# A streaming-encoder block on eight cores: last two hidden portions of the last token group summed together, a split last tile, bias by broadcast, and input-side weights in rows of 4 KB

**Trace summary.** One profiled execution on the slowest core, in us unless ns is written; L12 is line 12 of the kernel. 1 busy time (PEld: TensorE's weight loads), 2 busy tenths in 40 slices (PEclk: granted clock), 3 DMA queues, 4 the chain that ended last, 5 costly groups with the idle time before them and its releaser, 6 DMA issues.

```text
span 719.0 us, 11073 instructions; the slowest of 8 cores (709.9 to 719.0 us)
## 1 busy us (share of the span) xinstructions
PE 685.2 (95%) x3694; PEld 316.7 (44%) x3694; DVE 312.3 (43%) x372; ACT 181.9 (25%) x297; POOL 93.0 (13%) x216
## 2 busy tenths in 40 slices
PE   3979988999999999999999999999999999999994
PEld 1534533544444544444444444444444444444441
DVE  3447354446455445433333333233433333335657
ACT  4332553383363242011010100101010101013333
POOL 3211332222212311100100000100010000001112
PEclk9998999999999999999999999999999999999998
DMA  8978887086169644392540000630015300002224
GB/s 192 174 209 151 124 205 121 8 201 129 45 120 167 110 58 91 78 166 50 94 82 1 1 1 0 118 59 1 0 21 98 59 0 1 1 1 89 88 118 175
DMA packets 51286, 61.26 MB, mean 85 GB/s; under 512 B 32001, under 2 KB 42369, under 8 KB 50082
## 3 DMA queue, kind: packets, MB, share of 16 engines
q1 hardware_dynamic: 46482, 36.97, 21.8%
q0 software_dynamic: 4752, 23.60, 18.9%
HBM read 66.29 MB, written 10.52 MB: 107 GB/s over the span
## 4 chain that ended last, share of the span: by engine, by line
PE 82%; DMA 10%; DVE 2%; issue 2%; POOL 1%; SPq 1%; ACT 1%; POOLq 0%; DVEq 0%; ACTq 0%
PE psall L573 42%; PE psall L586 20%; PE psall L555 6%; PE psall L511 4%; DMA arena<-x 3%; PE psall L453 3%; PE psall L498 3%; DMA h_scratch<-arena 3%; DMA arena<-w_in 2%; PE psall L477 2%; DMA arena<-arena 2%; PE psall L526 1%; ACT arena L689 1%; POOL arena L330 1%; SPq L247 1%
## 5 line engine op out<-in xcount | busy, mean ns | idle before, releaser
L573 PE MATMUL psall<-arena 128*128 128x512 bf16 x1408 | 316.9, 379 | 0.3 <-ACT arena L766 0.3
L573 PEld LDWEIGHTS psall<-arena 128*128 128x128 bf16 x1408 | 137.6, 98 | 166.3 <-issue 0.8
L586 PE MATMUL psall<-arena 128*128 128x512 bf16 x704 | 164.8, 379 | 1.2 <-DVE arena L935 1.2
L929 DVE TENSOR_TENSOR arena<-arena,psall 128x512 bf16<-128x512 f32 x88 | 60.5, 687 | 191.8 <-PE psall L573 183.8
L935 DVE TENSOR_TENSOR arena<-arena,psall 128x1024 f32<-128x1024 f32 x80 | 97.6, 1221 | 87.9 <-PE psall L586 87.8
L766 ACT ACTIVATE arena<-psall 128x512 f32<-128x512 f32 x88 | 52.2, 595 | 325.6 <-PE psall L573 325.5
L586 PEld LDWEIGHTS psall<-arena 128*128 128x128 bf16 x704 | 68.7, 98 | 85.0 <-issue 2.6
L689 ACT ACTIVATE arena<-arena 128x1024 bf16<-128x1024 f32 (+1 forms) x49 | 51.8, 1056 | 101.0 <-DVE arena L935 47.1
L326 POOL TENSOR_SCALAR arena<-arena 128x1 f32<-128x1 f32 (+1 forms) x81 | 22.2, 275 | 290.8 <-ACT arena L689 215.5
L453 PE MATMUL psall<-arena 128*128 128x512 bf16 x256 | 57.2, 379 | 0.0
L555 PE MATMUL psall<-arena 128*128 128x512 bf16 x256 | 55.9, 379 | 0.0
(11 more groups left out here) (59 smaller groups left out, 277.0 us busy)
## 6 DMA issues: line engine op xcount, KB each, us to landing
arena<-h_scratch SPq DMA_DIRECT2D x32, 270.0 KB, 8.3
arena<-x SPq DMA_DIRECT2D x16, 512.0 KB, 9.9
y<-arena SPq DMA_DIRECT2D x16, 512.0 KB, 2.6
arena<-w_gate POOLq DMA_DIRECT2D x9, 512.0 KB, 7.7
arena<-w_up POOLq DMA_DIRECT2D x9, 512.0 KB, 10.7
arena<-w_in POOLq DMA_DIRECT2D x3, 1024.0 KB, 19.9
arena<-w_down POOLq DMA_DIRECT2D x3, 1024.0 KB, 7.6
arena<-w_down POOLq DMA_DIRECT2D x2, 1280.0 KB, 17.3
```

The source lines that it names most:

```text
L573: ins = pe.matmul(bank(bk), lhsT=wt[:, 1024 * c + 128 * dc:1024 * c + 128 * dc + 128], rhs=hnT[g][:, dc, :], start=(dc == 0), stop=(dc == 7))
L586: ins = pe.matmul(bank(bk + hf), lhsT=actT[ui % 2][:, c, 128 * j:128 * j + 128], rhs=wdb[p % 2][:, 1024 * c + 512 * hf:1024 * c + 512 * hf ...
L929: dve.tensor_tensor(out=actT[ui % 2][:, c, :], in0=sl[m % 2], in1=bank(PU_BANKS[m % 2]), op=ALU.mult).then_inc(s["v_act"], 1)
```

**Starting point.**

| what | value |
|---|---|
| median of 3 runs | 719.96 us |
| the profiled execution's own time | 720.55 us |
| its span (slowest core, core 4) | 719.0 us |
| spans of the 8 cores | 709.9 to 719.0 us |
| TensorE matmul busy | 685.2 us, 95% of the span |
| VectorE, ScalarE, GpSimd busy | 312.3, 181.9, 93.0 us |
| mean of a residual add, 128x1024 (L935) | 1221 ns |
| mean of a square, mostly 128x1024 (L689) | 1056 ns |
| median from issue to landing, w_in, 1024 KB in SBUF | 19.9 us |
| median from issue to landing, x, 512 KB | 9.9 us |

**Computes.**

```python
h = x
xn = rms_norm(h, norm1_g)
z = einsum('bsd,de->bse', xn, w_in)                   # 1024 -> 2048
y_a = gmlp_spatial_gating(z[..., :1024], ...)         # u * (W_s LN(v) + b_s), blocks of 128
y_b = conformer_conv_module(z[..., 1024:], ...)       # GLU, causal conv of 31 taps, LN, SiLU
h = h + einsum('bse,ed->bsd', concatenate([y_a, y_b]), w_out)
h = h + swiglu(rms_norm(h, norm2_g), w_gate, w_up, w_down)   # hidden size 2816
y = rms_norm(h, final_norm_g)
```

**Modification.** Five things are changed.

- The hidden portions 3 and 4 of the last token group become the last two units, and their down projections (4 + 4 chunks) are summed in PSUM in one go, after all gate and up products.
- The last tile is handled in halves: its adds, squares, scaling and store, the last half by ScalarE and its own DMA queue.
- The spatial gate's bias is loaded as one row early on and spread over the partitions by a matmul and a copy on ScalarE; the spatial weights (wst) are loaded early too.
- In the first three groups, the first transpose of the next group goes ahead of the second half of the convolution's loads on SyncE's queue.
- w_in and w_out are stored in DRAM as slabs of 128 rows of 4 KB; before, a partition's rows were up to 16 KB (w_in) and 32 KB (w_out) in one piece.

Core of the diff:

```diff
 HEAD = 2
-UNITS = [(p, g) for p in range(NP) for g in range(NG)]
+
+UNITS = [(p, g) for p in range(NP - 2) for g in range(NG)] + [(p, g) for p in (NP - 2, NP - 1) for g in range(NG - 1)]
+UNITS += [(NP - 2, NG - 1), (NP - 1, NG - 1)]
 NU = len(UNITS)
+CHUNKS = [sum(PORTIONS[p] for p, _ in UNITS[:ui]) for ui in range(NU + 1)]
+FINAL = 4 * (NU - 5)
+LAST = [(NU - 2, c) for c in range(PORTIONS[NP - 2])] + [(NU - 1, c) for c in range(PORTIONS[NP - 1])]
...
     xh_d = din("xh", [HALO, D])
-    win_d = din("w_in", [128, 4 * 4096])
-    wout_d = din("w_out", [128, 8 * D])
+    win_d = din("w_in", [16, 128, 1024])
+    wout_d = din("w_out", [8, 128, D])
...
             load_x_first(1)
+            sp.dma_start(out=bsrow[0:1, :], in_=bsb_d[0:1, :]).then_inc(s["d_bs"], 16)
...
+            sp.dma_start(out=wstf[:], in_=wst_d.rearrange("p (h i) -> p h i", h=4)).then_inc(s["d_wst"], 16)
...
             sp.wait_ge(s["d_wb0"], 16)
-            sp.dma_start(out=wstf[:], in_=wst_d.rearrange("p (h i) -> p h i", h=4)).then_inc(s["d_wst"], 16)
...
-            sp.dma_start(out=bsb[:], in_=bsb_d.rearrange("p (h i) -> p h i", h=4)).then_inc(s["d_bsb"], 16)
...
                 store_h(g, 3)
-                if g == NG - 1:
-                    transpose_tile(1 + NT + 3)
+                transpose_tile(1 + NT + 3 if g == NG - 1 else tile_of(4 * g + 4))
                 load_hs(g, 1)
                 if g < NG - 1:
-                    for j in range(4):
+                    for j in range(1, 4):
...
-            for t in range(NT):
+            for t in range(NT - 1):
                 sp.wait_ge(s["v_out"], t + 1)
                 sp.dma_start(out=y_v[:, t, :], in_=ot[t % 4][:]).then_inc(s[f"d_y{t % 4}"], 16)
+            sp.wait_ge(s["v_out"], NT)
+            sp.dma_start(out=y_v[:, NT - 1, 0:512], in_=ot[3][:, 0:512]).then_inc(s["d_y3"], 16)
             for i in range(4):
                 sp.wait_ge(s[f"d_y{i}"], 16 * (NT // 4))
+            sp.wait_ge(s["d_yh"], 16)
...
+
+            def y_rsqrt_last():
+
+                gp.wait_ge(s["a_sq3"], NT)
+                gp.wait_ge(s["a_lh"], 1)
+                i = n_eps[0] % 2
+                gp.tensor_scalar(out=eps[i], in0=ss3[:, NT - 1:NT], scalar1=ss3h, scalar2=RMS_EPS, op0=ALU.add,
+                                 op1=ALU.add).then_inc(s["g_eps"], 1)
+                n_eps[0] += 1
+                gp.wait_ge(s["g_eps"], n_eps[0])
+                gp.tensor_tensor(out=r3[:, NT - 1:NT], in0=eps[i], in1=half, op=ALU.pow).then_inc(s["g_r3"], 1)
...
                 lo, hi = 4096 * q + lo, 4096 * q + hi
-                gp.dma_start(out=win_f[:, lo:hi], in_=win_d[:, lo:hi]).then_inc(s[done], 16)
+                gp.dma_start(out=win_f[:, lo:hi].rearrange("p (c n) -> p c n", n=1024),
+                             in_=win_d[lo // 1024:hi // 1024].rearrange("c p n -> p c n")).then_inc(s[done], 16)
...
                         gp.wait_ge(s[f"d_hs{hf}"], 64)
-                    gp.dma_start(out=wout_f[:], in_=wout_d).then_inc(s["d_wout"], 16)
+                    gp.dma_start(out=wout, in_=wout_d.rearrange("c p n -> p c n")).then_inc(s["d_wout"], 16)
...
                 load_down(p)
-            for t in range(NT):
+            for t in range(NT - 1):
                 y_rsqrt(t)
+            y_rsqrt_last()
...
+            def down_last(j):
+
+                bk = PD_BANKS[j % 2]
+                wait_bank(bk, bk + 1)
+                for hf in range(2):
+                    for i, (ui, c) in enumerate(LAST):
+                        p = UNITS[ui][0]
+                        if j == 0 and hf == 0:
+                            pe.wait_ge(s[f"d_wd_{p % 2}"], 16 * load_count(p))
+                            pe.wait_ge(s["v_act"], CHUNKS[ui] + c + 1)
+                        ins = pe.matmul(bank(bk + hf), lhsT=actT[ui % 2][:, c, 128 * j:128 * j + 128],
+                                        rhs=wdb[p % 2][:, 1024 * c + 512 * hf:1024 * c + 512 * hf + 512],
+                                        start=(i == 0), stop=(i == len(LAST) - 1))
+                    if j == 3 and hf == 0:
+                        ins.then_inc(s["p_lh"], 1)
+                ins.then_inc(s["p_dn"], 1)
+                held[bk] = held[bk + 1] = (s["v_acc"], 4 * (NU - 2) + j + 1)
...
+
+            pe.wait_ge(s["d_bs"], 16)
+            pe.matmul(bank(6), lhsT=ones[0:1, :], rhs=bsrow[0:1, :], start=True, stop=True).then_inc(s["p_bs"], 1)
+            held[6] = (s["a_bs"], 1)
...
                     gate_up(ui, c)
-                    if c < 4:
+                    if c < 4 and ui < NU - 1:
                         down(ui - 1, c)
             for j in range(4):
-                down(NU - 1, j)
+                down_last(j)
...
             def y_square(t):
-                act.wait_ge(s["v_acc"], 4 * (NU - NG) + t + 1)
-                square(xres[:, t, :], 128, ss3[:, t:t + 1], "a_sq3", t + 1)
+                if t < NT - 1:
+                    act.wait_ge(s["v_acc"], FINAL + t + 1)
+                    square(xres[:, t, :], 128, ss3[:, t:t + 1], "a_sq3", t + 1)
+                else:
+                    act.wait_ge(s["v_lh"], 1)
+                    square(xres[:, t, 0:512], 128, ss3[:, t:t + 1], "a_sq3", t + 1)
+                    act.wait_ge(s["v_acc"], FINAL + t + 1)
+                    square(xres[:, t, 512:1024], 128, ss3h, "a_lh", 1)
...
             x_square(0)
+            act.wait_ge(s["p_bs"], 1)
+            act.copy(out=bsb, in_=bank(6).rearrange("p (h i) -> p h i", h=4)).then_inc(s["a_bs"], 1)
...
                     silu(ui, c)
-                    if c < 4 and ui - 1 >= NU - NG:
-                        y_square(4 * (ui - 1 - NU + NG) + c)
+                    if c < 4 and NU - 5 <= ui - 1 < NU - 2:
+                        y_square(4 * (ui - 1 - NU + 5) + c)
             for j in range(4):
                 y_square(NT - 4 + j)
+            act.wait_ge(s["v_og"], 1)
+            act.wait_ge(s["g_r3"], NT)
+            act.activation(out=ot[3][:, 512:1024], in_=ot[3][:, 512:1024], func=AF.Identity,
+                           scale=r3[:, NT - 1:NT]).then_inc(s["a_oh"], 1)
+            act.wait_ge(s["a_oh"], 1)
+            act.dma_start(out=y_v[:, NT - 1, 512:1024], in_=ot[3][:, 512:1024]).then_inc(s["d_yh"], 16)
...
+
+            def accumulate_last(j):
+                t, bk = NT - 4 + j, PD_BANKS[j % 2]
+                if j == 3:
+                    dve.wait_ge(s["p_lh"], 1)
+                    dve.tensor_tensor(out=xres[:, t, 0:512], in0=xres[:, t, 0:512], in1=bank(bk), op=ALU.add).then_inc(
+                        s["v_lh"], 1)
+                    dve.wait_ge(s["p_dn"], 4 * (NU - 2) + j + 1)
+                    dve.tensor_tensor(out=xres[:, t, 512:1024], in0=xres[:, t, 512:1024], in1=bank(bk + 1),
+                                      op=ALU.add).then_inc(s["v_acc"], 1)
+                else:
+                    dve.wait_ge(s["p_dn"], 4 * (NU - 2) + j + 1)
+                    dve.tensor_tensor(out=xres[:, t, :], in0=xres[:, t, :], in1=bank(bk, 1024), op=ALU.add).then_inc(
+                        s["v_acc"], 1)
+
+            def output_last():
+
+                t = NT - 1
+                dve.wait_ge(s["d_y3"], 16 * (t // 4))
+                dve.wait_ge(s["v_lh"], 1)
+                dve.wait_ge(s["v_acc"], FINAL + NT)
+                for hf in (1, 0):
+                    dve.tensor_tensor(out=ot[3][:, 512 * hf:512 * hf + 512], in0=xres[:, t, 512 * hf:512 * hf + 512],
+                                      in1=g3row[:, 512 * hf:512 * hf + 512], op=ALU.mult).then_inc(s["v_og"], 1)
+                output(NT - 2)
+                dve.wait_ge(s["g_r3"], NT)
+                dve.wait_ge(s["v_og"], 2)
+                dve.tensor_scalar(out=ot[3][:, 0:512], in0=ot[3][:, 0:512], scalar1=r3[:, t:t + 1], scalar2=1.0,
+                                  op0=ALU.mult, op1=ALU.mult).then_inc(s["v_out"], 1)
...
                     dve.wait_ge(s["p_rs"], 1)
-                    dve.wait_ge(s["d_bsb"], 16)
+                    dve.wait_ge(s["a_bs"], 1)
...
                     multiply(ui, c)
-                    if c < 4:
+                    if c < 4 and ui < NU - 1:
                         accumulate(ui - 1, c)
-                        t = 4 * (ui - 1 - NU + NG) + c
+                        t = 4 * (ui - 1 - NU + 5) + c
                         if t >= 1:
                             output(t - 1)
+                    if ui == NU - 1 and c == 0:
+                        output(NT - 5)
             for j in range(4):
-                accumulate(NU - 1, j)
-                if j == 0:
-                    output(NT - 5)
-                if j >= 2:
-                    output(NT - 6 + j)
-            for j in range(2, 4):
-                output(NT - 4 + j)
+                accumulate_last(j)
+                if j == 3:
+                    output_last()
+                elif j >= 1:
+                    output(NT - 5 + j)
...
```

(24 more changed lines are left out.)

**Forecast.** TensorE, busy 95% of the span with unchanged matmul work, was taken as the bound, so only its waits and the work after its last matmul could shrink: 3.0 + 3.5 + 2.0 = 8.5 us, giving 711.5 us, between 706 and 717.

**Effect.** The kernel now needs 0.93% less time.

The changed kernel took 712.88 us (median of 4 runs, 711.93 to 713.19) beside 719.79 us for the kernel before in the same comparison: a ratio of 0.9907, 95% interval 0.9886 to 0.9928, or 6.7 us less by the ratio (the two medians differ by 6.9). Some executions of any of these kernels run several per cent longer with the cores of one die at a lower granted clock; every median and ratio here is taken over the others. The profiled execution took 711.93 us with a span of 710.4 us (720.55 and 719.0 before); that pair is 8.6 us apart, so stretches read from the two traces add up to more than the measured gain, and are used here for where, not for how much.

A forecast was written before the change was run, and what follows sets the result against it.

The forecast's parts named there:

- the end: Around the last matmul: less work behind it and no waits for VectorE's adds, together 3.0 us less.
- the bias: First group: an early bias removes TensorE's 4.0 us wait for the spatial gate; 3.5 us credited, as queued work follows closely.
- the order of the transposes: Middle: TensorE waits 2.9 us for transposes; each group's first now goes before the scratch loads, saving 2.0 us.
- the rows: Rows of 4 KB: more and shorter rows for the same bytes; no profile row prices this, so put at nothing.
- waits for the last adds: Last down projections: two TensorE waits for VectorE's adds, 1.2 us, should go, since 16 matmuls per tile cover an add.
- The work behind the last matmul: End: of 8.9 us, half the add (1.22), square (1.06) and scaling (1.28) remain; about 1.8 us less.
- The rival that the prediction named: Start: short rows slow w_in's landing from 19.9 to 30 us, delaying first projections some 10 us; about 721.5 us; slower 0.06.

**Why the prediction was right, and where its sum was off.**

It said 711.5 us, between 706 and 717, from a sum of 8.5 us: 3.0 at the end, 3.5 from the bias, 2.0 from the order of the transposes, nothing from the rows. The kernel took 712.88 us; by the ratio 6.7 us were gained. So the direction and the main terms held, and the sum was 1.8 us too large.

**The main cause of the gain is the early bias.** It was reckoned at 3.5 us, as TensorE's 4.0 us wait for the first spatial gate less something for what follows. Put alone into the kernel before, it brought 4.5 us (714.50 us beside 718.69, ratio 0.9937, interval 0.9921 to 0.9952); taking it out of the changed kernel cost about 3.5 us. The mechanism was the forecast one, with a part more that the sum did not have: on the slowest core TensorE stood still for 4.0 us before the change and came back at a granted clock of 0.59 on average, so that eight matmuls took 3.57 us instead of 1.89. With the early bias alone that wait falls from 3.1 to 0.3 us as a mean over the cores, and the second group starts 4.7 us earlier (3.4 in the changed kernel).

**The end, reckoned at 3.0 us, is worth about that**: with the old end put back the changed kernel lost about 2.8 us. The 1.2 us of waits for the last adds are gone, as forecast. The work behind the last matmul was mis-sized: from 8.9 to 7.9 us in the profiled executions, a little under 1.0 us and not 1.8. The prediction halved an add, a square and a scaling. Half a tile takes more than half the time: 0.69, 0.63 and 0.72 us (the last of these now on ScalarE) instead of 1.22, 1.06 and 1.28, so 1.5 us less. And it left alone two things that grew by 0.3 us each. The store of half a tile takes no less than that of a whole one: 3.3 us from the end of the last scaling to the end of the span, against 3.0. GpSimd's two steps for the last factor took 0.52 and 1.30 us, where they had taken 0.98 and 0.55. In both kernels one of the two runs beside VectorE's scaling of the tile before and is slow: the first one before (0.98 us; 0.19 away from the scaling), the second one now (1.30 us; 0.55 away from it). The Trainium skill (SBUF — State Buffer, section Who interferes with whom) says that a VectorE instruction with two inputs in SBUF contends with a GpSimd instruction that reads SBUF. The trace agrees: the scaling has two such inputs and runs from 704.59 to 705.88 us, and the GpSimd step of 1.30 us runs from 704.99 to 706.29.

**The order of the transposes, reckoned at 2.0 us, came out near that size by luck.** The change moves only the first of four transposes ahead. The prediction took 2.0 us off a wait of 2.9 us. On the core it was read from the wait did not shrink at all (3.3 us after). What happens is seen over all cores: with the rest of the change in place and the old order the wait grows from 2.1 to 3.3 us on average, and the new order holds it at 1.6. Two other parts of the change make it grow, each when put alone into the kernel before: the early bias, with which TensorE comes to the third group sooner (2.7 us), and the rows of 4 KB, with which it does not (3.5 us). Putting the old order back cost about 2.9 us, of which 2.1 us show right behind the third group's v projection. The waits themselves differ by 1.7 us; beside them that projection ran at a lowered clock on five cores of eight with the old order, and on one with the new.

**The rows of 4 KB were the term that was wrong.** The prediction saw no row that prices them and put them at nothing. They cost time: alone in the kernel before 1.5 us (ratio 1.0021, interval 1.0009 to 1.0034). In the changed kernel the measured times do not tell them from nothing (with long rows again 710.80 us, ratio 0.9894 against 0.9907). The rival that the prediction named, that short rows slow w_in and hold up the first projections by some 10 us, had the sign right and the place and the size wrong: the wait for w_in's first part stayed (2.2 to 2.7 us with the rows alone, 2.2 to 2.9 before). What came late was the last part, needed at about 44 us, by 1.4 to 2.3 us on every core. In the kernel before this is hidden by the wait for the bias, and the loss comes in the third group: TensorE waits 3.5 us for transposes instead of 2.1, and is 2.3 us behind when that group's v projection is done. In the changed kernel, where the wait for the bias is gone, the last part of w_in is waited for by 1.0 to 1.8 us in the open, and the second group starts at 54.9 us on average instead of 53.7 with long rows.

The terms as measured, 3.5 or 4.5 for the bias, 2.8 for the end, 2.9 for the order, less 0.9 or 1.5 for the rows, sum to 7.7 to 9.3 us where 6.7 were measured. Each term carries about 2 us of uncertainty either way, except the two that ran alone (about 1), so the shares of the end and the order are not settled more finely than that. Nor was it tried which of the two weights in short rows costs more, or what the early load of the spatial weights does by itself.

**What to carry to other kernels.**

A small constant that arrives behind large loads can hold up the main engine for several microseconds (4.0 here) and cost its clock as well; one row loaded early and spread by a matmul removed that for 2 KB of traffic. A layout of rows is priced by who waits for which load, and the bill can come far behind the load: here the shorter rows brought another queue's first token tile 3.4 us sooner, which nothing was waiting for, and the kernel lost 1.5 us, first seen at the transposes of a later group. When one wait is removed, look at the next one on all cores and not on the one that is shown first: here the repair that seemed to do nothing on that core kept the next wait from growing on the others.

**What the runs showed of the hardware.**

With rows of 4 KB (7056 packets on the software queue instead of 4752, the same bytes) the loads on the other queue gained at first: the first token tile behind w_in was ready to square at 38.4 us on average instead of 41.8, and the weights of the spatial gate landed in 8.2 us on average instead of 12.8, while TensorE had to wait for the last 1 MB of w_in and w_out landed in 19.9 us instead of 16.7. How the queues share the engines was not measured by itself.

The gap that the late bias left cost more than its length: on core 4, 4.0 us of standing still were followed by a stretch of 6.8 us at a granted clock of 0.59. It was so on six of the eight cores (eight matmuls in 3.2 to 3.6 us behind waits of 2.9 to 4.0 us), but on core 6 a wait of 3.2 us was followed by matmuls at full clock. The waits for transposes of the third group do the same: with the old order in the changed kernel 3.40 us of waiting on core 6 were followed by 9.7 us at 0.71, while on core 3 waits of 1.67 and 2.30 us left the clock up. So a wait of this length may or may not cost clock, and its price is read from the matmuls behind it, core by core.
